# Prompt attention by parity of the far keys, heads in pairs, and a new order of the mLSTM projection jobs

## What was changed

Queries and far keys (the first 768 of the 1024 that a core sees) are ordered by parity. A query meets the 384 far keys of its own parity and all 256 near keys, 640 in place of 1024. The far scores are computed on tiles of 64 rows by 64 columns of TensorE: two parities and the two heads of a pair. Heads go through scores, transposes and values in pairs; scores, turn and values are placed after alternate `mk` jobs. Bias tiles are in three buffers instead of two, each filled by three transfers. The parts of a wide job are 384, 384 and 264 columns instead of three times 344. The `mk`, `mq` and `mo` jobs of a block alternate, and weight tiles are dealt to the early slots in a new order; which tile is split at which job changes with it.

```diff
-CW = N // 3
+DENSE = 2 * P
+FAR = SEQ - DENSE
+RUN, QR = FAR // 2, OWN // 2
+NK = DENSE + RUN
+CHUNKS = (slice(0, RUN), slice(RUN, FAR), slice(FAR, N))
...
-    wide("mk", [0])
-    narrow("mq", [0])
-    narrow("mo", [0])
-    narrow("mq", [1])
-    wide("mk", [1])
-    narrow("mo", [1])
-    narrow("mq", [2])
-    narrow("mo", [2])
-    wide("mk", [2])
-    narrow("mq", [3])
-    narrow("mo", [3])
-    wide("mk", [3])
+    for j in range(NP):
+        t = tile("mk", j)
+        job("mk", j, 0, [t], "dve")
+        narrow("mq", [j])
+        job("mk", j, 1, [t], "dve")
+        narrow("mo", [j])
+        job("mk", j, 2, [t], "dve")
...
+FIRST_MK, FIRST_MV = TILES.index(("mk", 0)), TILES.index(("mv", 0))
+EARLY_SLOT = [t % EARLY_SLOTS for t in range(FIRST_MK)] + [(1, 2, 3, 0, 2, 3)[i % 6] for i in range(FIRST_MV - FIRST_MK)] + [1, 2, 3, 0]
...
         def bias_load(eng, h):
-            if h >= 2:
-                eng.wait_ge(l_ready, h - 1)
+            if h >= NBIAS:
+                eng.wait_ge(l_ready, h - NBIAS + 1)
+            elif h == NBIAS - 1:
+                eng.wait_ge(g_turned, 1)
             else:
                 eng.wait_ge(g_rows, 1)
-            eng.dma_start(bias[h % 2][:, :], A["prompt_bias"][h]).then_inc(bias_landed[h % 2], 16)
-
-        def scores(pe, h):
-            if h == 0:
+            s = h % NBIAS
+            rows = A["prompt_bias"][h].rearrange("(i r) k -> r i k", r=2)
+            eng.dma_start(bias_near[s][:, :], rows[:, :, FAR:]).then_inc(bias_landed[s], 16)
+            for r in range(2):
+                eng.dma_start(bias_far[s][QR * r:QR * (r + 1), 0:FAR - 1], rows[r, :, r:r + FAR - 1]).then_inc(bias_landed[s], 16)
+
+        NEAR, FARS = (PS[:, 3, 0:DENSE], PS[:, 5, 0:DENSE]), (PS[:, 4, 0:RUN], PS[:, 6, 0:RUN])
+
+        def scores(pe, p):
+
+            if p == 0:
                 wait_taken(pe, "aq")
                 pe.wait_ge(x_norm, 1)
             else:
-                pe.wait_ge(l_ready, h)
-            for g in range(2):
-                mm = nc.tensor.matmul(PS[:, 3 + g, :], aq[pair_rows(h), h // 2, 0:OWN], akT[pair_rows(h), h // 2, 512 * g:512 * g + 512],
-                                      start=True, stop=True, tile_position=(HD * (h % 2), 0))
+                pe.wait_ge(pt_taken, 2 * p)
+            for e in range(2):
+                nc.tensor.matmul(NEAR[e], aq[pair_rows(e), p, 0:OWN], akT[pair_rows(e), p, FAR:SEQ],
+                                 start=True, stop=True, tile_position=(HD * e, 0), skip_group_check=True)
+            for r in range(2):
+                rows = slice(QR * r, QR * (r + 1))
+                for e in range(2):
+                    mm = nc.tensor.matmul(FARS[e][rows], aq[pair_rows(e), p, rows], akT[pair_rows(e), p, RUN * r:RUN * (r + 1)],
+                                          start=True, stop=True, tile_position=(HD * e, QR * r), skip_group_check=True)
             mm.then_inc(s_ready, 1)
 
         def logits(dve, h):
 
-            dve.wait_ge(s_ready, h + 1)
-            dve.wait_ge(bias_landed[h % 2], 16 * (h // 2 + 1))
+            s, e = h % NBIAS, h % 2
+            dve.wait_ge(s_ready, h // 2 + 1)
+            dve.wait_ge(bias_landed[s], 16 * BIAS_LOADS * (h // NBIAS + 1))
             if h >= 2:
-                dve.wait_ge(pt_ready, h - 1)
+                dve.wait_ge(pv_ready, h - 1)
             elif h == 0:
                 dve.wait_ge(g_turned, 1)
-            nc.vector.tensor_tensor_reduce(logit[h % 2][:, :], PS[:, 3:5, :].rearrange("p a b -> p (a b)"), bias[h % 2][:, :],
-                                           -1.0, -3 * NEG, ALU.add, ALU.min, negm[:, h:h + 1]).then_inc(l_ready, 1)
+            nc.vector.tensor_tensor_reduce(logit[e][:, 0:DENSE], NEAR[e], bias_near[s][:, :], -1.0, -3 * NEG,
+                                           ALU.add, ALU.min, negm[:, h:h + 1])
+            chains["dve"](nc.vector.tensor_tensor_reduce(logit[e][:, DENSE:], FARS[e], bias_far[s][:, 0:FAR:2], -1.0, -3 * NEG,
+                                                         ALU.add, ALU.min, negf[:, h:h + 1]))
+            nc.vector.tensor_tensor(negm[:, h:h + 1], negm[:, h:h + 1], negf[:, h:h + 1], ALU.min).then_inc(l_ready, 1)
...
         def turn_probs(pe, h):
             pe.wait_ge(p_ready, h + 1)
-            if h:
-                pe.wait_ge(pt_taken, h)
-            else:
-                pe.wait_ge(x_norm, 1)
-            for j in range(NTB):
-                mm = nc.tensor.transpose(PS[:, 5 + j // 4, (j % 4) * P:(j % 4 + 1) * P], logit[h % 2][:, j * P:(j + 1) * P], IDENT[:, :])
+            for b in range(NK // P):
+                mm = nc.tensor.transpose(PS[:, 3 + 2 * (h % 2) + b // 4, b % 4 * P:(b % 4 + 1) * P], logit[h % 2][:, b * P:(b + 1) * P], IDENT[:, :])
             mm.then_inc(pt_ready, 1)
...
-            for j in range(NTB):
-                mm = nc.tensor.matmul(PS[:, 7, h * HD:(h + 1) * HD], PT[:, j, :], vtok[:, j, h * HD:(h + 1) * HD],
-                                      start=(j == 0), stop=(j == NTB - 1))
+            cols = slice(h * HD, (h + 1) * HD)
+            PT = logit[h % 2][:, :].rearrange("p (b q) -> p b q", q=P)
+            for b in range(2):
+                nc.tensor.matmul(PS[:, 7, cols], PT[:, b, :], vtok[:, FAR // P + b, cols], start=(b == 0), stop=False, skip_group_check=True)
+            for b in range(3):
+                for r in range(2):
+                    rows = slice(QR * r, QR * (r + 1))
+                    mm = nc.tensor.matmul(PS[rows, 7, cols], PT[:, 2 + b, rows], vtok[:, 3 * r + b, cols], start=False, stop=(b == 2),
+                                          tile_position=(0, QR * r), skip_group_check=True)
             mm.then_inc(pv_ready, 1)
...
         for i in range(3 * NP):
-            then("mk", i // 3, i % 3, *([("scores", i)] if i < H else []), *([("turn", i - 1)] if 1 <= i <= H else []),
-                 *([("values", i - 2)] if 2 <= i <= H + 1 else []))
+            then("mk", i // 3, i % 3, *(([("values", i // 2 - 1)] if 2 <= i <= H else []) + ([("scores", i // 2)] if i < H else []) if i % 2 == 0 else
+                                        [("turn", i // 2)] if i < H else []))
...
             if kind in ("av", "mv"):
                 return min(t + (3 if part >= 2 else 2 if act else 1), FIRST_LATE)
+            if kind in ("mk", "mq", "mo"):
+                at = {("mk", 0): 0, ("mq", 0): 1, ("mk", 1): 2, ("mo", 0): 3, ("mk", 2): 4}[kind, part]
+                return min(FIRST_MK + 3 * i + ((3, 3, 4, 4, 5) if act else (2, 3, 3, 4, 4))[at], FIRST_LATE)
```

More of the change, by code:

```diff
@@ L147 @@
 _plain_slots = list(range(EARLY_SLOTS + MEM_SLOTS, SLOTS - 1))
-RINGS_OF_SLOTS = ((range(FIRST_LATE), range(EARLY_SLOTS)), (MEM[1:], range(EARLY_SLOTS, EARLY_SLOTS + MEM_SLOTS)),
+FIRST_MK, FIRST_MV = TILES.index(("mk", 0)), TILES.index(("mv", 0))
+EARLY_SLOT = [t % EARLY_SLOTS for t in range(FIRST_MK)] + [(1, 2, 3, 0, 2, 3)[i % 6] for i in range(FIRST_MV - FIRST_MK)] + [1, 2, 3, 0]
+RINGS_OF_SLOTS = (*(([t for t in range(FIRST_LATE) if EARLY_SLOT[t] == s], (s,)) for s in range(EARLY_SLOTS)), (MEM[1:], range(EARLY_SLOTS, EARLY_SLOTS + MEM_SLOTS)),
                   ([t for t in PLAIN if t not in FFN], _plain_slots[0:PLAIN_SLOTS]), (FFN, _plain_slots[PLAIN_SLOTS:] + _plain_slots[0:PLAIN_SLOTS]),
@@ L210, in build @@
         m0, table_warm = SMALL[:, 234:235], SMALL[:, 1:2]
+        negf, rcol_far = SMALL[:, 60:60 + H], SMALL[:, 68:68 + FAR // P]
         tails = SMALL[:, 236:236 + 12 * NP].rearrange("p (k c j) -> p k c j", c=2, j=3)
@@ L247, in build, with pair_rows, by_parity @@
         count = {"stores": 0, "high": 0, "low": 0, "halves": None}
+        def pair_rows(h):
+            return slice(HD * (h % 2), HD * (h % 2) + HD)
+        def by_parity(x):
+            return x.rearrange("p (i r) -> p r i", r=2)
         class Chain:
@@ L343, in wide_block @@
             jb = JOBS[n]
-            t, b, c = jb["tiles"][0], bank_of(n), slice(jb["part"] * CW, (jb["part"] + 1) * CW)
+            t, b, c = jb["tiles"][0], bank_of(n), CHUNKS[jb["part"]]
             products = ((0, 0), (0, 1)) if jb["kind"] == "gates" else ((0, 0), (0, 1), (1, 0))
             for w, part in products:
-                mm = nc.tensor.matmul(PS[:, b, 0:CW], view(t, w, KB, P)[:, k], xhl[:, k, part, c],
+                mm = nc.tensor.matmul(PS[:, b, 0:c.stop - c.start], view(t, w, KB, P)[:, k], xhl[:, k, part, c],
                                       start=(k == 0 and w == 0 and part == 0), stop=(k == KB - 1 and (w, part) == products[-1]))
@@ L413, in x_block, with x_block_by_parity @@
             return xflat[:, off:off + P]
+        def x_block_by_parity(k, part, tb):
+            if tb >= FAR // P:
+                return x_block(k, part, tb)
+            off = (k * 2 + part) * N + tb % 3 * DENSE + tb // 3
+            return xflat[:, off:off + DENSE:2]
         def own(c0, w):
@@ L434, in build @@
         W_FIRST = {0: 0, 2: 1}
```

(90 more changed lines are left out.)

## The program it belongs to

```python
# one decoder layer; the prompt has 1024 tokens, D = 1024, 8 attention heads of 64, 8 mLSTM heads of 64
DIL_GROUPS = ((128, 1), (512, 4), (2048, 16))      # distances 0, d, 2d, .. up to the window, backwards only
z = rmsnorm(x, g_mix) @ w_in                       # -> aq, ak, av, mLSTM q and k, mv, mo, gates
for window, dil in DIL_GROUPS:                     # ALiBi penalty, softmax over the keys at these distances
    o, l = dilated_prompt(aq, ak, av, window, dil, slopes)
att = combine_groups(outs, lses)                   # merged by the softmax denominators
q, k = silu(causal_conv(mlstm_qk, width=4))        # then the mLSTM, projection, cross attention, SwiGLU
```

## The kernel as it stood

| | us |
|---|---|
| median of 3 runs | 580.2 (580.06 to 581.82) |
| the profiled execution's own time | 583.02 |
| its span, slowest core (eight cores: 569.5 to 581.2) | 581.2 |
| TensorE busy | 557.3 (96%) |
| TensorE weight loads busy | 524.3 (90%) |
| VectorE busy | 210.4 (36%) |
| ScalarE busy | 194.4 (33%) |
| GpSimd busy | 66.0 (11%) |
| DMA, mean rate | 162 GB/s |

### One profiled run, no edit

How to read it: one execution, slowest core, us unless ns; L and a number is a source line. 1 busy time by engine, 2 the same in 40 slices (tenths; PEclk the granted TensorE clock), 3 DMA queues, 4 the chain that set the end, 5 groups by cost and what they waited for, 6 DMA issues and landing times.

```text
span 581.2 us, 9933 instructions; the slowest of 8 cores (569.5 to 581.2 us)
## 1 busy us (share of the span) xinstructions
PE 557.3 (96%) x4250; PEld 524.3 (90%) x4250; DVE 210.4 (36%) x385; ACT 194.4 (33%) x324; POOL 66.0 (11%) x113
## 2 busy tenths in 40 slices
PE   7999999999999999999999987799999999999995
PEld 6999999997878799586999987799799999999995
DVE  3959830103373734661363370214401222221001
ACT  5974221213362624241653231424322400001002
POOL 0041200001000022200002480030003000000111
PEclk9899999999999999999999999699999999999999
DMA  8632430204514229913005969198219998887701
GB/s 226 221 109 73 131 116 1 73 1 127 186 68 146 73 72 292 346 41 100 10 1 139 344 193 241 56 300 284 73 43 326 341 354 283 287 267 239 261 3 39
DMA packets 27451, 94.24 MB, mean 162 GB/s; under 512 B 4104, under 2 KB 4392, under 8 KB 27408
## 3 DMA queue, kind: packets, MB, share of 16 engines
q1 hardware_dynamic: 22640, 76.00, 40.1%
q0 software_dynamic: 4768, 17.61, 9.7%
HBM read 87.73 MB, written 5.86 MB: 161 GB/s over the span
## 4 chain that ended last, share of the span: by engine, by line
PE 83%; DMA 5%; DVE 4%; issue 4%; ACT 3%; POOL 0%; SPq 0%; DVEq 0%; POOLq 0%; ACTq 0%
PE psum L394 27%; PE psum L406 19%; PE psum L347 14%; DMA w_raw<-in_weights 4%; PE psum L1242 3%; PE psum L698 3%; PE psum L378 2%; PE psum L740 2%; PE psum L725 1%; DMA x_raw<-in_xT 1%; PE psum L852 1%; PE psum L812 1%; PE psum L1477 1%; PE psum L1410 1%; PE psum L1022 1%
## 5 line engine op out<-in xcount | busy, mean ns | idle before, releaser
L406 PE MATMUL psum<-w_hi,x_parts 128*128 128x256 f32 x576 | 105.4, 285 | 1.9 <-DVE ml_k_T L554 1.2
L347 PE MATMUL psum<-x_parts,w_hi 128*128 128x344 f32 x432 | 102.9, 331 | 2.9 <-DVE x_parts L478 2.6
L394 PE MATMUL psum<-gained,w_raw 128*128 128x136 f32 x832 | 97.3, 279 | 0.0
L394 PEld LDWEIGHTS psum<-gained,w_raw 128*128 128x128 f32 x832 | 96.7, 190 | 0.4 <-issue 0.4
L406 PEld LDWEIGHTS psum<-w_hi,x_parts 128*128 128x128 f32 x576 | 89.1, 191 | 3.5 <-DVE ml_k_T L554 1.4
L406 PE MATMUL psum<-w_lo,x_parts 128*128 128x256 f32 x288 | 81.2, 282 | 0.0
L347 PEld LDWEIGHTS psum<-x_parts,w_hi 128*128 128x128 f32 x432 | 75.3, 194 | 5.0 <-DVE x_parts L478 2.1
L309 DVE TENSOR_TENSOR w_lo<-w_raw,w_hi 128x1024 fp32r<-128x1024 f32 x37 | 46.6, 1261 | 88.5 <-ACT w_hi L298 88.3
L298 ACT ACTIVATE w_hi<-w_raw 128x1024 fp32r<-128x1024 f32 x44 | 45.9, 1054 | 88.0 <-DMA w_raw<-in_weights 88.0
L347 PE MATMUL psum<-x_parts,w_lo 128*128 128x344 f32 x192 | 61.8, 322 | 0.0
L406 PEld LDWEIGHTS psum<-w_lo,x_parts 128*128 128x128 f32 x288 | 54.9, 191 | 0.0
(11 more groups left out here) (300 smaller groups left out, 773.7 us busy)
## 6 DMA issues: line engine op xcount, KB each, us to landing
w_raw<-in_weights SPq DMA_DIRECT2D x129, 512.0 KB, 5.2
x_raw<-in_xT SPq DMA_DIRECT2D x8, 516.0 KB, 10.5
bias<-in_prompt_bias POOLq DMA_DIRECT2D x8, 512.0 KB, 4.4
w_raw<-in_weights SPq DMA_DIRECT2D x8, 384.0 KB, 4.5
out_kT_s<-k_T POOLq DMA_DIRECT2D x1, 2064.0 KB, 10.5
k_T<-in_win_kT POOLq DMA_DIRECT2D x1, 2048.0 KB, 16.0
v_rows<-in_win_v POOLq DMA_DIRECT2D x1, 2048.0 KB, 15.0
out_v_s<-v_rows POOLq DMA_DIRECT2D x1, 2048.0 KB, 11.4
```

Source lines behind the costliest of these rows:

```text
L347: mm = nc.tensor.matmul(PS[:, b, 0:CW], view(t, w, KB, P)[:, k], xhl[:, k, part, c], start=(k == 0 and w == 0 and part == 0), stop=(k == K ...
L394: mm = nc.tensor.matmul(PS[:, b, 0:NO], w_raw[s][:, i * P:(i + 1) * P], x(k), start=(k == 0), stop=(k == last))
L406: mm = nc.tensor.matmul(PS[:, b, 0:2 * P], lhs(k, part, jb["part"]), view(t, w, 4, 2 * P)[:, i], start=(k == 0 and w == 0 and part == 0), ...
```

## A guess before measuring

TensorE was taken to set the pace, unless a wait takes its place. 12 us less TensorE work against some 8 us of wait before mv gave about 4 us faster: 576 us, range 568 to 583.

## Timing with the edit

New time over old: 1.0052, so slower.

The changed kernel takes 583.8 us (median of 6 runs; the kernel before 580.6 in 6): 1.0052 times the time of before, 95% interval 1.0035 to 1.007.

A forecast was written before the change was run, and what follows sets the result against it.

The forecast's parts named there:

- the gain of the tiles: TensorE work in the prompt attention: scores, transposes and values together were to take 12 us less.
- Tiles on different halves of TensorE overlap: Scores in the prompt attention: 2.4 us a pair after, from 3.82 before, so 5.7 us less in four pairs.
- Transposes and values: Prompt attention: transposes from eight to five a head, about 3.1 us less; values 3 us less, the least certain term.
- A wait of some 8 us before the mv jobs: End of the mLSTM jobs: VectorE needs about 17 to 18 us, TensorE has about 9 us of work, so TensorE waits.
- The softmax work in pairs, on fewer columns, should fit under the wide jobs: Softmax of the prompt attention: hidden under the wide jobs, so no cost was put in the sum.

## Afterwards

### Why the prediction was wrong

The prediction was 576 us, 4 us faster. The kernel took 583.8 us, 0.5% slower. The main cause: the smaller tiles freed about 18.7 us of TensorE, and two waits of TensorE for weights that VectorE had not yet split, 4.2 and 8.9 us, with some 5.6 us lost at half clock behind them, took nearly all of it back. Only the longer wait was in the prediction. Luck had a part too: the gain of the tiles was forecast 6.7 us too small, which hid part of the miss; by 18.7 us won against the forecast wait of 8 the kernel should have been 11 us faster. With both waits removed, by asking for two bias tiles earlier and by putting the last block's jobs in the order of before, the kernel took 566.1 us, 0.9751 times the kernel before (0.9706 to 0.9795).

- **Tiles on different halves of TensorE overlap: right, and more than was forecast.** From the old trace, 16 matmuls on alternating row halves in 1.04 to 1.09 us against 1.73 us, it put the scores at 2.4 us a pair. They took 1.51 us, against 3.82 before, for the same number of columns. The four far tiles of a pair overlapped across rows and columns. The page "TensorE: Matmul & The Clock Gate" of the Trainium skill, section "Part 3: Packing small matmuls — row/col tiling", says that tiles at different positions run at once in the array; the trace agrees (eight instructions of 384 columns in 0.88 us).
- **Transposes and values: right in kind, small in size.** Forecast 3.1 and 3 us less; 3.9 (4 x 0.97) and 5.6 (4 x 1.39) measured. With the scores, 18.7 us in place of 12.
- **A wait of some 8 us before the mv jobs (the mLSTM values), since their second weight tile is split on VectorE behind two convolutions, conv_q and conv_k 2: right.** It was 8.9 us. (The old mv start it was compared with, 19.9 us after the weights were asked for, was that of the second mv job; the first began 15.6 us after. The wait was worked out from the new order, so this did no harm.) With conv_k 2 alone moved behind the first mv job it was 5.0 us and the kernel took 578.4 us; with the last block's order put back it was gone and the kernel took 570.9 us.
- **"The softmax work in pairs, on fewer columns, should fit under the wide jobs": this step failed.** The prediction put this at nothing, and it cost a wait of 4.2 us before mo 2, a narrow projection job. The bias tiles of heads 6 and 7 did not come in time for the logits, and VectorE does conv_k 1 and the split of mo 2's weights after the logits. The loads stood in GpSimd's program behind copies that wait for the end of mk 1, at 175 us, and each head's three transfers take longer to ask for and to land than the single one of before. With the loads alone moved ahead of the copies, the wait fell to 0.8 us and the kernel took 577.0 us.
- **The clock was left out of the sum.** Behind each new hole TensorE worked at 1.2 GHz for some 6 us. The jobs there took 7.96 us where they take 5.07 at full clock, and 8.52 us where they take 5.87: about 5.6 us that no term held. In the kernel before, this region was at 1.00 throughout. The same page of the Trainium skill, section "Why this matters for your kernels", warns that a gap in TensorE's work brings the clock down to half; here the clock was down at the end of the gaps of 4.2 and 8.9 us, and stayed at 1.00 where they were taken away.
- **Before the attention** every core needed about 1.2 us more from its first av job to its first scores (54.5 or 54.6 before, 55.8 after), which was not forecast. About 0.4 us is the wider first part of mk 0 (384 columns for 344), which must be done before the scores. The av jobs grew by 0.8 us.

By these terms 18.7 us are won, against 13.1 of new waits less the 1.2 that stood there before, and 5.6 of clock. That leaves 1.2 us; measured, the stretch from the first prompt scores to the first scores of the sample fell from 101.9 to 100.1 us, on the mean of eight cores. The 1.2 us ahead of the attention take this back, and so do 0.7 us at the very end, also not forecast: on every core the span from the first matmul with the memory values to the end grew from 157.3 to 158.0 us, and the last output transfers landed 2.6 and 2.8 us after they were asked for, in place of 2.2 and 1.9. Why they do is open. In sum the kernel comes out some 0.1 to 0.7 us slower, where the profiled spans differ by 0.4 and the medians by about 3 us. The traced run of the kernel before, at 583.0 us, was one of its longest, and that hides most of the difference; the rest stays open. Behind the attention, from the first memory-key job to the first cross-attention scores, the cores of one run took from 78.0 to 87.6 us (79.1 to 86.7 before, with the mean the same within 0.2 us), and the slowest core sets the time; whether the change shifts that spread from run to run was not tried.

### What to carry to other kernels

When a change takes work out of the engine that sets the pace, go through every other queue in program order and ask what will now be the last to arrive: here a load stood behind unrelated copies on GpSimd, and a weight split behind two convolutions on VectorE. The first order was harmless in the kernel before: GpSimd asked for head 6's bias behind the same copies, at 179.5 us, and TensorE did not wait for weights there. The second came with the new order of the jobs, which left two wide jobs instead of three to cover it. Count each new gap of TensorE with the half-clock stretch behind it: the 4.2 us gap cost about 7.1 us and the 8.9 us gap about 11.6 us.

### What the runs showed of the hardware

- Four tiles of 64x64 at different rows and columns overlap in float32: eight instructions of 384 columns took 0.88 us. At the rate of the old full-width scores (four instructions of 512 columns in 1.91 us) they would take 2.87 us one after another.
- Value matmuls with 64 weight columns on alternating column halves ran at twelve in about 0.5 us, 42 ns each, where those with 128 weight columns took 108 ns each (sixteen in 1.73 us) with the same 64 moving columns.
- Behind a gap of 4.2 us in TensorE's work the granted clock stood at 0.50 for about 6 us, and in the gap of 8.9 us it fell before TensorE took up work again; behind the gap of 1.2 us at the mv jobs of the kernel before it stayed at 1.00.
- Half clock did not quite double a job's time: the narrow job mo 2, right behind its wait, took 3.76 us at 0.50 and 2.10 us at 1.00.
- The clock also fell without any gap. In both kernels TensorE counts as busy throughout the stretch behind 2.05 us of matmuls with 8 weight rows, and the clock was at 0.69 there from 275 to 280 us before and at 0.74 after.
- A bias tile of 512 KB in one transfer took GpSimd 0.54 us to ask for and landed 4.4 us later (median). In three transfers it took 1.9 us to ask for, and the far parts landed 7.4 us later.
- The av jobs that read x with a stride of two columns as weights went with 0.8 us more in 18 jobs (50.7 to 51.5 us). That the stride is the reason was not tried.
